# A twelfth slot for gathered expert rows, in half of a ring of one-hots and the place of the residual

**Trace summary.** One profiled execution on the slowest core, in us unless ns is written; L12 is line 12 of the kernel. 1 busy time (PEld: TensorE's weight loads), 2 busy tenths in 40 slices (PEclk: granted clock), 3 DMA queues, 4 the chain that ended last, 5 costly groups with the idle time before them and its releaser, 6 DMA issues.

```text
span 777.1 us, 7906 instructions; the slowest of 8 cores (772.0 to 777.1 us)
## 1 busy us (share of the span) xinstructions
PE 610.1 (79%) x2850; PEld 311.2 (40%) x2850; DVE 353.7 (46%) x1029; ACT 159.0 (20%) x423; POOL 205.8 (26%) x138
## 2 busy tenths in 40 slices
PE   3999988888899999978866756434257799999775
PEld 1544533333356655423323545333245333543211
DVE  3011010021012110003366999999999986385321
ACT  0110110103112111001210899610392000000001
POOL 3000000000000000000051638949366874334310
PEclk9899999999999999999976657755558999999999
DMA  8999999999999999999999999999989999999995
GB/s 254 335 335 340 337 341 338 337 340 339 338 338 338 339 338 338 342 339 339 337 309 333 325 331 336 331 332 330 334 296 321 325 332 334 329 331 330 331 337 170
DMA packets 37195, 254.11 MB, mean 327 GB/s; under 512 B 5692, under 2 KB 5948, under 8 KB 6579
## 3 DMA queue, kind: packets, MB, share of 16 engines
q1 hardware_dynamic: 18436, 131.86, 50.3%
q0 software_dynamic: 18576, 121.48, 46.9%
q10 hardware_dynamic: 144, 0.26, 0.2%
HBM read 265.81 MB, written 0.52 MB: 343 GB/s over the span
## 4 chain that ended last, share of the span: by engine, by line
PE 35%; DMA 30%; DVE 20%; issue 11%; ACT 3%; POOL 1%; SPq 0%; POOLq 0%; ACTq 0%; DVEq 0%
DMA w_raw<-weights 15%; PE ps_g L1139 9%; DMA raw_slots<-peer_v,v_idx 9%; DVE raw_slots L1035 9%; PE ps_g L1125 8%; PE ps_g L1408 6%; DMA raw_slots<-peer_u,idx 3%; DVE z_slot L1035 3%; DMA hgd_slot<-peer_v,v_idx 3%; PE ps_t L1149 2%; PE ps_x L1199 2%; PE ps_s L1179 2%; DVE ps_x L843 1%; PE ps_t L1350 1%; ACT ob L573 1%
## 5 line engine op out<-in xcount | busy, mean ns | idle before, releaser
L1139 PE MATMUL ps_g<-w_raw,op 128*64 128x512 f32 x512 | 126.7, 621 | 26.4 <-DMA w_raw<-weights 25.2
L367 POOL DMA_INDIRECT z_slot<-peer_u,idx x18 | 34.6, 1921 | 393.8 <-DVE idx L757 373.8
L1035 DVE SCALAR_TENSOR_TENSOR raw_slots<-raw_slots,n 128x2048 f32<-128x2048 f32 x41 | 93.0, 2287 | 4.7 <-DMA raw_slots<-peer_u,idx 4.6
L1408 PE MATMUL ps_g<-raw_slots,foldc 128*64 128x512 f32 x320 | 74.9, 601 | 8.8 <-DMA raw_slots<-peer_v,v_idx 8.7
L367 POOL DMA_INDIRECT raw_slots<-peer_u,idx x41 | 73.9, 1802 | 25.6 <-DVE raw_slots L1035 14.9
L1125 PE MATMUL ps_g<-w_raw,xg 128*128 128x512 f32 x128 | 60.5, 634 | 12.7 <-DMA w_raw<-weights 12.7
L1139 PEld LDWEIGHTS ps_g<-w_raw,op 128*64 128x64 f32 x512 | 33.9, 139 | 87.4 <-issue 53.7
L379 POOL DMA_INDIRECT raw_slots<-peer_v,v_idx x39 | 49.0, 1258 | 42.2 <-PE ps_g L1408 30.5
L1149 PEld LDWEIGHTS ps_t<-cst,ysb 128*128 128x128 f32 x304 | 38.4, 198 | 33.2 <-issue 30.8
L634 DVE TENSOR_TENSOR h<-h,ps_t 128x256 f32<-128x256 f32 x8 | 3.4, 422 | 103.7 <-PE ps_t L1149 103.7
L1339 PE MATMUL ps_x<-use_tab,oat 128*128 128x128 f32 x128 | 25.9, 373 | 28.7 <-DVE ps_x L843 17.1
(11 more groups left out here) (272 smaller groups left out, 831.6 us busy)
## 6 DMA issues: line engine op xcount, KB each, us to landing
w_raw<-weights SPq DMA_DIRECT2D x120, 1024.0 KB, 34.3
memf<-mem_f SPq DMA_DIRECT2D x1, 2048.0 KB, 36.8
x_fm<-x_win SPq DMA_DIRECT2D x1, 1024.0 KB, 7.9
poolw<-pool_w SPq DMA_DIRECT2D x1, 1024.0 KB
keyf<-keys SPq DMA_DIRECT2D x1, 1024.0 KB, 30.8
raw_slots<-peer_u,idx POOLq DMA_INDIRECT x41
raw_slots<-peer_v,v_idx POOLq DMA_INDIRECT x39
z_slot<-peer_u,idx POOLq DMA_INDIRECT x18
```

What stands on the lines that cost most here:

```text
L367: pool.indirect_dma_start(slot[n % SLOTS], None, peer_u, bass.IndirectOffsetOnAxis(ap=idx[:, i, k:k + 1], axis=0)).then_inc(rows_in[n % SL ...
L1035: dve.scalar_tensor_tensor(rows, rows, 1.0, n3[:, :], ALU.mult, ALU.mult, accum_out=dots[:, i, k:k + 1]).then_inc(dot_ok, 1)
L1139: ins = pe.matmul(bank[half, :], a, w, start=j == 0 and n < 2, stop=last and n >= 2)
L1408: ins = pe.matmul(ps_g[b][s * TOK:(s + 1) * TOK, :], foldc[:, i, k], slot[m % SLOTS][:, c * COLS:(c + 1) * COLS], start=False, stop=n == T ...
```

**Timings so far.**

| what | value |
|---|---|
| time, median of 3 runs | 780.67 us (778.28 to 784.44) |
| the profiled execution: its own time, and its span on the slowest core | 778.9 us, 777.1 us |
| spans of the eight cores | 772.0 to 777.1 us |
| TensorE, VectorE, ScalarE, GpSimd busy | 610.1, 353.7, 159.0, 205.8 us |
| moved by DMA | 254.11 MB at a mean of 327 GB/s |
| weights / gathers, share of the 16 DMA engines' span | 50.3% / 46.9% |
| one dot (128x2048) on VectorE | 2.29 us |

**Reference program.**

```python
h = h + concat([gated(n), pooled(n)]) @ w_out          # n = rmsnorm(h) @ w_in, split
h = h + memory_cross_attention(h, mem, ...)            # 4 heads, 256 memory tokens
n = rmsnorm(h, g_peer)
q = (n @ w_query).reshape(T, 8, 2, 128)
s = einsum('thpc,hpkc->thpk', q, sub_keys)             # 2 x 128 keys per head
top_s, top_i = top_k(s, 16)                            # 16 x 16 pairs, best 16 kept
idx, gates = ...                                       # (T, 8, 16) experts out of 16384
ue = take(u_table, idx); a = gelu(einsum('td,thkd->thk', n, ue)) * gates
ve = take(v_table, idx); h = h + einsum('thk,thkd->td', a, ve)
out = rmsnorm(h, g_final)
```

**Patch.** A twelfth slot, `op_slot`, lies across the upper half of the region `op` (so far the upper 8 places of `ob_c2`) and `h`. The ring is cut to 8 places. The order of gathers has two holes: in round one neither the slot in `hgd` nor the new one is used. The waits of both come in round two. The query scores are worked out at the end of their own group of units, not two units later, and some of VectorE's pieces go between other dots.

```diff
-PLACE = {use: q for q, use in enumerate(ORDER)}
+RING = 8
...
-SLOTS = ZSLOTS + GRAW + 1
+SLOTS = ZSLOTS + GRAW + 2
+HOLES = range(ZSLOTS + GRAW, SLOTS)
+for _n in HOLES:
+    ORDER.insert(_n, None)
+PLACE = {use: q for q, use in enumerate(ORDER) if use}
...
-    ob_c2 = at("ob_c2", [P, TOPK, P], F32, r_op)
+    ob_c2 = at("ob_c2", [P, RING, P], F32, r_op)
+    assert base[0] == r_op + 8 * KB
     h = at("h", [P, KT, TOK], F32, region(4 * KB))
+    op_slot = at("op_slot", [P, D], F32, r_op + 4 * KB)
+    slot = [t[:, :] for t in z_slots] + [raw_slots[:, n] for n in range(GRAW)] + [hgd_slot[:, :], op_slot[:, :]]
...
+        def landed(q):
+            return 16 * (q // SLOTS + (q % SLOTS not in HOLES))
...
             def gather(n):
+                if n in HOLES:
+                    return
...
-                elif n < SLOTS:
+                elif n - SLOTS == HOLES[0]:
                     pool.wait_ge(unit_done, N_UNITS)
-                if n >= SLOTS:
+                elif n - SLOTS == HOLES[1]:
+                    pool.wait_ge(gfin_ps, 2)
+                    pool.wait_ge(h_added, 1)
+                if n >= SLOTS and n - SLOTS not in HOLES:
                     was, done = ORDER[n - SLOTS]
                     pool.wait_ge(dot_ok if was == "u" else add_ok, done + 1)
...
-                    if GROUPS[e][0] == "query":
-                        queries(GROUPS[e][1], e)
...
-                if u - 2 in ENDS and GROUPS[ENDS[u - 2]][0] == "query":
-                    query_scores(GROUPS[ENDS[u - 2]][1])
+                if u in L_QY:
+                    queries(L_QY.index(u), ENDS[u])
+                    query_scores(L_QY.index(u))
...
-                if n >= HALF + TOPK:
-                    dve.wait_ge(ob_used, n - TOPK + 1)
-                dve.tensor_scalar(ob_c2[:, n % TOPK], iota[:, :], ab[:, 1, n:n + 1], own[:, n:n + 1],
+                if n >= HALF + RING:
+                    dve.wait_ge(ob_used, n - RING + 1)
+                dve.tensor_scalar(ob_c2[:, n % RING], iota[:, :], ab[:, 1, n:n + 1], own[:, n:n + 1],
...
-                for i in range(2):
-                    if u == L_QY[i] + 2:
-                        best_keys(i)
-                        best_pairs(i)
-                        expert_numbers(i)
+                if u in L_QY[0:2]:
+                    best_keys(L_QY.index(u))
+                    best_pairs(L_QY.index(u))
+                    expert_numbers(L_QY.index(u))
...
             def gone_sum(n):
-                if n >= HALF + TOPK:
-                    dve.wait_ge(cd_used, n - HALF - TOPK + 1)
-                dve.tensor_scalar(ob_c2[:, n % TOPK], iota[:, :], ab[:, 1, n:n + 1], gone[:, n:n + 1],
+                if n >= HALF + RING:
+                    dve.wait_ge(cd_used, n - HALF - RING + 1)
+                dve.tensor_scalar(ob_c2[:, n % RING], iota[:, :], ab[:, 1, n:n + 1], gone[:, n:n + 1],
...
-                if n == 43:
+                if n == 46:
                     coefficients(1)
                     split(1)
-                if n == 44:
+                if n == 50:
                     third_uses()
...
-                if n in (3, 4, 5):
-                    (best_keys, best_pairs, expert_numbers)[n - 3](2)
-                if n in (9, 10, 11):
-                    (best_keys, best_pairs, expert_numbers)[n - 9](3)
+                if n in (1, 2, 3):
+                    (best_keys, best_pairs, expert_numbers)[n - 1](2)
+                if n in (5, 6, 7):
+                    (best_keys, best_pairs, expert_numbers)[n - 5](3)
...
-                if u - 1 in ENDS and ENDS[u - 1] >= FOLD0:
+                if u - 1 in ENDS and ENDS[u - 1] >= FOLD0 and u - 1 not in L_QY:
                     fold(ENDS[u - 1])
...
-                for i in range(PAIRS):
-                    if u == L_QY[i] + 2:
-                        key_scores(i)
+                if u in L_QY:
+                    fold(ENDS[u])
+                    key_scores(L_QY.index(u))
...
+            ins.then_inc(h_added, 1)
```

More of the change, by code:

```diff
@@ L149, in hybrid_block @@
     assert N_UNITS % RAW == 0
-    slot = [t[:, :] for t in z_slots] + [raw_slots[:, n] for n in range(GRAW)] + [hgd_slot[:, :]]
     r_top = r_a + 40 * KB
@@ L287, in hybrid_block @@
             sem("iota_ok"), sem("nab_ok"), sem("dist_ok"), sem("oa_ok1"), sem("ob_ok"), sem("at_ps"), sem("oat_ok"), sem("ob_used"))
+        h_added = sem("h_added")
         fix_ok, dup_ok, third_ok = sem("fix_ok"), sem("dup_ok"), sem("third_ok")
@@ L369, in gather @@
                                             ).then_inc(rows_in[n % SLOTS], 16)
-                elif n == 2 * TILES - 1:
+                elif n == len(ORDER) - 1:
                     for b in range(2):
@@ L387, in _ @@
             pool.tensor_copy(h[:, :, :], x_fm[:, :, TOK:WIN]).then_inc(h_init, 1)
-            for n in range(2 * TILES):
+            for n in range(len(ORDER)):
                 gather(n)
@@ L1032, in _ @@
                 q = PLACE["u", n]
-                dve.wait_ge(rows_in[q % SLOTS], 16 * (q // SLOTS + 1))
+                dve.wait_ge(rows_in[q % SLOTS], landed(q))
                 rows = slot[q % SLOTS]
@@ L1306, in _ @@
                 b, s = k // 8, k // 4 % 2
-                pe.matmul(ps_g[b][s * TOK:(s + 1) * TOK, k % 4 * P:k % 4 * P + P], h[:, k], ident,
-                          start=k % 4 == 0, stop=False)
+                ins = pe.matmul(ps_g[b][s * TOK:(s + 1) * TOK, k % 4 * P:k % 4 * P + P], h[:, k], ident,
+                                start=k % 4 == 0, stop=False)
+            ins.then_inc(h_added, 1)
             for s in range(SETS):
@@ L1326, in _ @@
                         pe.wait_ge(obd_ok, n - HALF + 1)
-                        b = ob_c2[:, n % TOPK]
+                        b = ob_c2[:, n % RING]
                     quarter = n // TOPK * P
@@ L1348, in gone_table @@
                         pe.wait_ge(cd_ok, n - HALF + 1)
-                        b, used = ob_c2[:, n % TOPK], cd_used
+                        b, used = ob_c2[:, n % RING], cd_used
                     pe.matmul(ps_t[n // HALF][:, 0:P], oa[:, n], b, start=n % HALF == 0, stop=n % HALF == HALF - 1).then_inc(used, 1)
@@ L1401, in _ @@
                 if n < TILES - 1:
-                    pe.wait_ge(rows_in[m % SLOTS], 16 * (m // SLOTS + 1))
+                    pe.wait_ge(rows_in[m % SLOTS], landed(m))
                 for b in range(2):
```

**Predicted.** The DMA engines were taken to bound the stretch from the first gather on. Filling two holes gave 2.5 us, 2.0 counted; 8 us of TensorE waits were taken as absorbed, giving 778.6 us, range 773.5 to 783.5.

**Effect.** Slower: a run takes 0.92% more time than it did.

The changed kernel takes 787.49 us (median of 7 runs) against 780.32 us for the kernel before, also 7 runs, on the same chip: a ratio of 1.0092, 95% interval 1.0073 to 1.011. It is slower by about 7.2 us. The profiled execution has a span of 785.6 us on its slowest core, core 6, with 775.8 to 785.6 us over the eight.

A forecast was written before the change was run, and what follows sets the result against it.

The forecast's parts named there:

- the coupling of VectorE to TensorE by the ring of eight: At the one-hots of dropped uses: VectorE cannot finish them ahead, TensorE waits some 8 us in all, absorbed by queued gathers.
- the gone sums: TensorE's sums over dropped uses: some 4 us of waiting there and again at the next ones, absorbed.
- the engines stay fed: TensorE has caught up by 708 us, where gathers queue over eight deep, so its waits leave the DMA engines busy.
- the wait in the first filling: First filling of the ring: a wait named only in the strongest way to slower, with no size of its own.
- a rival: Strongest way to slower: ring waits drain the queue, some 8 us come through less 2.0 gained, 786 us; no separate chance.
- a reserve only at 708 us: Late in the chain: a gather needs 26.10 us to land, over eight gathers deep, enough to cover TensorE's waits.
- The gain of 2.0 us: Twelfth slot and late slots left out of round one fill two DMA holes: 2.5 us summed, 2.0 counted.
- The hole at the late slot of round one: After GpSimd stood 21.17 us behind the last weights: DMA 0.94 busy over 10 us, 0.6 us idle, to be refilled.
- The other hole: Where VectorE works out the roles of the uses: DMA 0.81 busy over 10 us, 1.9 us idle, covered by one more gather.
- The premise that DMA bounds the stretch: From the first gather at 390 us to the last landing: DMA engines 0.99 to 1.00 busy in most of it, gather bytes unchanged.

**Why the prediction was wrong.**

The forecast was no change to speak of (778.6 us, 773.5 to 783.5); the kernel was 0.92% slower, 787.49 us. That is still within 1%, to which 0.83 had been given, but it lies beyond the range and clear of noise.

**The main cause.** VectorE makes one-hots of second keys (128x128 tiles that mark the key of each use) between its dots, into a ring that the change cut from 16 to 8 places. The ninth must wait until TensorE has used the first. TensorE uses them in the order of all 64 uses, behind ScalarE's one-hots, and comes to the first one of the ring only at about 480 us, when VectorE has been ready since 469 us. VectorE stood 12.9 to 15.5 us on every core, and with it the dots that free the slots of the gathers. With the ring of eight put into the kernel before for this filling alone, the ratio was 1.0099 (1.0079 to 1.0119); with the twelve slots and the ring of eight kept, and only the last 24 one-hots made later, it was 1.0000 (0.9989 to 1.0011). So the wait makes a loss of this size alone, and without it none is left. That 0.99% and 0.92% are so near each other is in part chance: in the kernel before with that ring VectorE stood only 1.6 to 9.7 us, and the new schedule (query scores earlier, both late slots left out of round one, pieces of VectorE moved), under which ScalarE began 4.6 us later, lengthened that to 12.9 to 15.5 us. With the changed kernel's schedule and ring but eleven slots the ratio was 1.0150 (1.0127 to 1.0173), with twelve slots on the same chip 1.0124 (1.0104 to 1.0143).

**The step that failed** was the coupling of VectorE to TensorE by the ring of eight. The prediction added it up only where the one-hots of dropped uses are made (the gone sums), found that "the engines stay fed" there, and put the wait in the first filling at nothing in the sum. It stood only in a rival, without a row that would price it. That rival's 786 us (786.7 by its own terms) came near the measured time by luck: its 8 us were those of the gone sums, which cost nothing. The first filling was the one to work out. Two rows of the trace of before do so, the ninth one-hot of VectorE and the first ones of ScalarE:

```profile
470.33 0.60 DVE L783 TENSOR_SCALAR ob_c<-iota,ab,own 128x128 f32<-128x128 f32 x2
431.88 2.44 ACT L542 ACTIVATE dist<-iota,nab 128x128 f32<-128x128 f32 x8
```

VectorE made its first pair at 459.4 us and a pair each 2.73 us, so the ninth fell due at about 470 us; ScalarE began at 431.9 us and takes 5.3 us for each of the eight sets ahead, so use 32 comes after 474 us, plus its own set. That makes a wait of some 8 us (an estimate from these rows), before the new schedule adds to it. In the changed kernel ScalarE starts 4.6 us later, and the ninth is due a little sooner, at 468.6 us.

**Why a stand of VectorE costs time though the DMA engines are full.** The prediction looked for a reserve only at 708 us, where a gather needs 26.10 us to land, and not where the queue is short. The gathers in flight are the reserve, and while VectorE stands they are used up without a sign in the busy share: with the ring of eight alone, the DMA share was 1.00 from 430 to 560 us and 0.88 from 560 to 620 us on a core that had stood 6.6 us, so 7.2 us were lost nearly a hundred microseconds later, where VectorE works out the roles of the uses and frees slots slowly. That work was not longer (GpSimd waited 6.59 us for a slot with it and without), but came 10 us later than on the same core of a kernel in which VectorE never waited for the ring, and found fewer gathers in flight: 8 had been issued from 450 to 480 us, where that kernel had issued 11. On a core that stood 1.6 us the share was 0.99. The queue was at its limit in just that place before the change: its lowest stretch was 0.81 over 10 us.

**The gone sums** (TensorE's sums over dropped uses, whose one-hots go through the same ring later; predicted: TensorE waits 4 us twice and the time is absorbed) were right in effect and too large in size. Between two additions TensorE needed 5.27 us for 3.77, so it waited 1.5 us each time, and with the ring cut there alone the ratio was 1.0004 (0.999 to 1.0018). Behind that place the last gather of the chain that ended last needed 26.10 us to land before and 32.21 us in the changed kernel, so the reserve there is real.

**The gain of 2.0 us** was not there. The hole at the late slot of round one was filled (0.94 to 0.98 busy), but the last weights came 4.6 us later. On one chip ScalarE, which follows them, began its one-hots at 423.4 to 431.0 us with the new schedule, eleven slots and the ring of sixteen, and at 419.3 to 425.4 us with the old schedule. That the gathers put the weights off, on the same engines, is argued and not isolated by a run. The other hole, 1.9 us on the slowest core of one trace, was taken for a property of the kernel. In a kernel with the gathers of before, in a later set of runs, the same 10 us were 1.00 busy, and there the kernel with twelve slots, the ring of eight and the last 24 one-hots made later gained nothing (1.0000). Even when the queue did run dry, the twelfth slot was worth 1.3 us by the medians (1.0124 against 1.0150, overlapping intervals), not the 3.1 us of one gather; it may be worth nothing.

The premise that DMA bounds the stretch held as long as gathers were in flight: from 620 to 750 us the cores moved 327 to 338 GB/s at a share of 0.99 or 1.00. The Trainium skill, in "DMA: Bandwidth & Descriptors", section Specifications, puts the limit of the HBM for one core at about 358 GB/s. The traces stay under it with every core streaming (338 GB/s at the most in that stretch), which agrees with a limit there but does not measure it. The Trainium skill says in "Trainium Architecture — The Big Picture", section Inside one NeuronCore, that each engine has its own instruction stream and is tied to the others only by semaphores. The 13.3 us agree with that: the wait for a place in the ring held up the dots behind it in VectorE's stream, and once it was over, at 481.97 us, they ran one each 2.73 us without waiting for rows.

**What to carry to other kernels.**

Before a ring is shortened, put two times beside each other for each round: when the producer wants the first place again, and when the consumer, in its own order and behind its own suppliers, has used it. A full transfer queue is a store of time and not a proof that a wait is free: follow the number in flight to its lowest point, which here came nearly a hundred microseconds behind the wait. Where the wait is only one of order, moving the producer's work can win it back and still save the memory; here it cost nothing that could be measured (1.0000, 0.9989 to 1.0011).

**What the runs showed of the hardware.**

Two things were not expected. A wait of 6.6 us on VectorE left the DMA share at 1.00 over the next 90 us and took 7.2 us of it from 560 us on. And the kernel before took 780.32, 769.74 and 770.92 us in three sets of runs, 1.4% apart at the most, more than the effect under study. The last two are of two different chips; that the first is of a third is not on record. The holes of the queue are not the same either: from 560 to 620 us the cores were 0.96 to 1.00 busy in the first trace, and 0.98 to 1.00 in a kernel with the same gathers in the second set, where the 10 us that had been 0.81 were 1.00.
